# Attention scores over 64 rows per head in alternating halves of the array, values to 64 partitions per key head

### What is the reference?

```python
q = rope(q)                                   # x1, x2 = the two halves of a head's 64 values
k = rope(k)
qb = q.reshape(b, nb, ATT_BLOCK, ATT_KV_HEADS, grp, ATT_HD)      # nb = 8 blocks of 128, grp = 4
kb = jnp.concatenate([kp[:, :-2], kp[:, 1:-1], kp[:, 2:]], axis=2)   # three blocks of keys
vb = jnp.concatenate([vp[:, :-2], vp[:, 1:-1], vp[:, 2:]], axis=2)
sc = jnp.einsum('bnqhgd,bnkhd->bnhgqk', qb, kb).astype(jnp.float32) * (ATT_HD ** -0.5)
# then: band mask, softmax with a sink logit per head, and the sum over vb
```

### What was edited?

Every head's 64 values now stand in their natural order, two neighbouring heads of the same key head per tile of `q_a`. A score product takes 64 rows of the array, rows 0 to 63 for even heads of a group and 64 to 127 for odd ones; both halves of `km[kv]` hold the keys of key head `kv`. A value product has 64 columns of weights and writes 64 partitions, 0 to 63 for key head 0 and 64 to 127 for key head 1, and the two key heads take turns, except after the last block, where `last_values` does each key head in one go. The rotation multiplies with the sine in four pieces of 32 rows in place of two of 64. `vs` is half as wide, its memset is gone, and TensorE's loop over the blocks is unrolled.

```diff
             def scores(i, kv):
                 for a in range(GRP):
-                    mm = pe.matmul(ps[:, 2 + a, 0:3 * P], qs[:, a, :], span(km[kv], i * P, 3 * P), start=True, stop=True)
+                    rows = slice(64 * (a % 2), 64 * (a % 2) + 64)
+                    mm = pe.matmul(ps[:, 2 + a, 0:3 * P], qs[rows, 2 * kv + a // 2, :], km[kv][rows, i * P:i * P + 3 * P],
+                                   start=True, stop=True)
                 mm.then_inc(s_done, 1)
...
+            def value_part(bank, kv, j):
+                mine = slice(64 * kv, 64 * kv + 64)
+                return pe.matmul(ps[mine, bank, :], vs[:, kv, j, :], pT[kv][:, j, :], start=j == 0, stop=j == 2)
+
             def values(i):
...
-                for kv in range(2):
-                    for j in range(3):
-                        mm = pe.matmul(ps[:, 6, :], vs[:, kv, j, :], pT[kv][:, j, :],
-                                       start=kv == 0 and j == 0, stop=kv == 1 and j == 2)
+                for j in range(3):
+                    for kv in range(2):
+                        mm = value_part(6, kv, j)
...
-            with pe.Fori(1, CH // 2) as it:
-                for b in range(2):
-                    attention_block(2 * it + b, 2 * it + (U_GATE + b), (U_GATE + b) % 2, 2 * it + (b - 1))
+            for i in range(2, CH):
+                attention_block(i, U_GATE + i, (U_GATE + i) % 2, i - 1)
...
+            def rotate_heads(n, bank, term, even, j):
+
+                dve.wait_ge(unit_done, n + 1)
+                for r in (32, 0, 96, 64):
+                    to, of = slice(r ^ 32, (r ^ 32) + 32), slice(r, r + 32)
+                    dve.tensor_tensor(term[to, :], slot(bank)[of, :], sinr[of, :], ALU.mult).then_inc(att_term, 1)
+                dve.tensor_tensor(even, slot(bank), cosr[:, :], ALU.mult).then_inc(evac, 1)
+                dve.wait_ge(att_term, 4 * j + 4)
+                dve.wait_ge(evac, n + 1)
...
-                dve.tensor_tensor(km[r % 2][rows, P:P + TOK], kc2[rows, :], rot2[rows, :], ALU.add).then_inc(kmask_done, 1)
+            for kv in range(2):
+                of = slice(64 * kv, 64 * kv + 64)
+                for to in (slice(0, 64), slice(64, P)):
+                    dve.tensor_tensor(km[kv][to, P:P + TOK], kc2[of, :], rot2[of, :], ALU.add).then_inc(kmask_done, 1)
```

More of the change, by code:

```diff
@@ L226, in block_program @@
         qs = at("qs", [P, QA, P], F32, offset=AT_BLO + 19 * KB)
-        vs = at("vs", [P, 2, 3, P], F32, offset=AT_BLO + 21 * KB)
+        vs = at("vs", [P, 2, 3, 64], F32, offset=AT_BLO + 21 * KB)
         p0 = at("p0", [P, GRP, 3 * P], F32, offset=AT_P0)
@@ L281, in block_program @@
         rope_ready, rot_term, rotated = sem("rope_ready"), sem("rot_term"), sem("rotated")
+        att_term = sem("att_term")
         k_turned, k_nat, v_turned, v_nat = sem("k_turned"), sem("k_nat"), sem("v_turned"), sem("v_nat")
@@ L948, in last_values @@
                 for j in range(3):
-                    mm = pe.matmul(ps[:, 0, :], vs[:, kv, j, :], pT[kv][:, j, :],
-                                   start=kv == 0 and j == 0, stop=kv == 1 and j == 2)
+                    mm = value_part(0, kv, j)
                 return mm
@@ L1870, in retention_head @@
                     scale_rope(1)
-                    rotate_q(n, q_a[:, 0, :], 2 * h + 2)
+                    rotate_heads(n, 2 * (U_RET % 2), v_t, q_a[:, 0, :], 0)
+                    dve.tensor_tensor(q_a[:, 0, :], q_a[:, 0, :], v_t[:, :], ALU.add).then_inc(rotated, 1)
+                    dve.wait_ge(rotated, 2 * h + 3)
                 else:
@@ L1892, in _ @@
                 n = U_ATT + j
-                rotate(n, 2 * (n % 2), rot2, q_a[:, j, :], 2 * RH + j)
+                rotate_heads(n, 2 * (n % 2), rot2, q_a[:, j, :], j)
                 dve.tensor_tensor(q_a[:, j, :], q_a[:, j, :], rot2[:, :], ALU.add).then_inc(rotated, 1)
@@ L1901, in _ @@
                     dve.memset(vpad[:, CH + 1, :], 0.0).then_inc(pads, 1)
-                    dve.memset(vs[:, :, :, :], 0.0).then_inc(pads, 1)
             n = U_ATT + QA
[L1904 to L1908, removed]
-                dve.tensor_tensor(km[r % 2][rows, P:P + TOK], kc2[rows, :], rot2[rows, :], ALU.add).then_inc(kmask_done, 1)
+            rotate_heads(n, 2 * (n % 2), rot2, kc2[:, :], QA)
+            dve.wait_ge(pads, 4)
+            for kv in range(2):
+                of = slice(64 * kv, 64 * kv + 64)
+                for to in (slice(0, 64), slice(64, P)):
+                    dve.tensor_tensor(km[kv][to, P:P + TOK], kc2[of, :], rot2[of, :], ALU.add).then_inc(kmask_done, 1)
             dve.wait_ge(kmask_done, 4)
@@ L2173, in _ @@
                     pool.wait_ge(va_nat, 1)
-                    pool.wait_ge(pads, 5)
-                    pool.tensor_copy(vs[:, 0, :, 0:64], vpad[:, bass.ds(i, 3), 0:64])
-                    pool.tensor_copy(vs[:, 1, :, 64:128], vpad[:, bass.ds(i, 3), 64:128]).then_inc(vs_done, 1)
+                    pool.wait_ge(pads, 4)
+                    pool.tensor_copy(vs[:, 0, :, :], vpad[:, bass.ds(i, 3), 0:64])
+                    pool.tensor_copy(vs[:, 1, :, :], vpad[:, bass.ds(i, 3), 64:128]).then_inc(vs_done, 1)
             with pool.Fori(0, KT // 2) as i:
@@ L2202, in _tables @@
     for half in (64, 32):
+        sign = np.where(p % (2 * half) < half, 1.0, -1.0)[:, None]
         inv = (np.float32(10000.0) ** (-np.arange(half, dtype=np.float32) / np.float32(half))).astype(np.float32)
         ang = (pos[None, :] * inv[p % half][:, None]).astype(np.float32)
-        sign = np.where(p < 64, 1.0, -1.0)[:, None]
         rope += [np.cos(ang), np.sin(ang) * sign]
@@ L2214, in _tables @@
     return mats, grids, cols, rope, band
-def _pairs(lead):
-    return [64 * h + 32 * part + d for part in range(2) for h in lead for d in range(32)]
 def kernel(**inputs):
@@ L2264 @@
         mix += [m[h:h + 1] for m in ret] + [gr_units[2 * h:2 * h + 2]]
-    q_order = [c for i in range(QA) for c in _pairs((i, GRP + i))]
-    mix += [units(q_a[:, q_order]), units(k_a[:, _pairs((0, 1))]), units(v_a), units(gate_a)]
+    mix += [units(q_a), units(k_a), units(v_a), units(gate_a)]
     o_order = [64 * hd + d for i in range(QA) for hd in (i, GRP + i) for d in range(64)]
```

### What did one profiled run look like?

The page is one execution under the profiler, slowest core; times in us unless marked ns, Lnnn a source line. Parts: engine busy times, 40 slices in busy tenths (PEclk is TensorE's granted clock), DMA queues, the critical chain, the costliest instruction groups (busy, mean ns, idle before and its releaser), DMA issues. The chain is left out here.

```text
span 2094.0 us, 26033 instructions
## 1 busy us (share of the span) xinstructions
PE 2048.4 (98%) x9240; PEld 1669.6 (80%) x9240; DVE 1317.5 (63%) x1469; ACT 731.7 (35%) x975; POOL 899.5 (43%) x564
## 2 busy tenths in 40 slices
PE   8999999989999999999999999999999999999997
PEld 7888888877877888888877668888888888877876
DVE  7766666677776443543755546457866666677775
ACT  5433333343334311211134445324433333333432
POOL 0243433478995221221211112253343434479992
PEclk8999999999999999999999999999999999999998
DMA  3233232464343111112111114341322332373532
GB/s 134 96 111 105 91 114 95 150 226 161 132 160 134 58 61 51 50 60 70 65 47 41 40 50 151 131 148 72 124 97 100 110 105 91 134 272 129 196 97 81
DMA packets 106862, 227.25 MB, mean 109 GB/s; under 512 B 9392, under 2 KB 30000, under 8 KB 106800
## 3 DMA queue, kind: packets, MB, share of 16 engines
q1 hardware_dynamic: 75680, 175.14, 24.6%
q10 hardware_dynamic: 31120, 51.29, 7.1%
HBM read 165.05 MB, written 61.34 MB: 108 GB/s over the span
## 5 line engine op out<-in xcount | busy, mean ns | idle before, releaser
L2026 POOL TENSOR_TENSOR w_lo<-stage,w_hi 128x1024 fp32r<-128x1024 f32 x54 | 142.5, 2638 | 434.7 <-ACT w_hi L997 434.7
L1615 DVE SCALAR_TENSOR_TENSOR x<-ps,x 128x512 f32<-128x512 f32 x280 | 186.9, 685 | 109.1 <-PE ps L668 107.5
L599 PE MATMUL ps<-a_hi,w_hi 128*128 128x512 f32 x752 | 253.2, 404 | 0.7 <-DVE a_lo L1967 0.7
L599 PE MATMUL ps<-a_hi,w_lo 128*128 128x512 f32 x752 | 242.8, 390 | 0.0
L599 PE MATMUL ps<-a_lo,w_hi 128*128 128x512 f32 x752 | 242.6, 390 | 0.0
L2041 POOL TENSOR_TENSOR gb<-gb,rstd 128x512 f32<-128x512 f32 x42 | 92.4, 2200 | 322.5 <-DVE gb L1547 302.5
L599 PEld LDWEIGHTS ps<-a_hi,w_lo 128*128 128x128 f32 x752 | 141.4, 188 | 29.9
L599 PEld LDWEIGHTS ps<-a_lo,w_hi 128*128 128x128 f32 x752 | 141.7, 188 | 29.5
L599 PEld LDWEIGHTS ps<-a_hi,w_hi 128*128 128x128 f32 x752 | 140.4, 188 | 29.8 <-DVE a_lo L1967 1.1
L668 PE MATMUL ps<-t_hi,hi 128*128 128x512 f32 x352 | 140.4, 399 | 11.6 <-DVE x L1615 7.2
L668 PE MATMUL ps<-t_lo,hi 128*128 128x512 f32 x352 | 138.4, 393 | 0.0
(11 more groups left out here) (312 smaller groups left out, 4649.9 us busy)
## 6 DMA issues: line engine op xcount, KB each, us to landing
stage<-wstream SPq DMA_DIRECT2D x56, 512.0 KB, 3.3
b_spill<-diff SPq DMA_DIRECT2D x88, 256.0 KB, 3.6
st_a<-win SPq DMA_DIRECT2D x42, 512.0 KB, 3.4
st_b<-win SPq DMA_DIRECT2D x42, 512.0 KB, 4.0
t_lo<-b_spill SPq DMA_DIRECT2D x40, 512.0 KB, 7.6
b_spill<-rawv SPq DMA_DIRECT2D x66, 256.0 KB, 4.1
a_lo<-b_spill SPq DMA_DIRECT2D x30, 512.0 KB, 5.6
x<-xT SPq DMA_DIRECT2D x16, 512.0 KB, 6.7
```

Source lines behind the costliest of these rows:

```text
L599: mm = pe.matmul(ps[:, bank, :], w[0:r, k, :], mv[0:r, k, HALF * half:HALF * half + HALF], start=first and part == 0, stop=final and part ...
L1615: dve.scalar_tensor_tensor(out=x[:, m, part], in0=ps[:, bank, :], scalar=0.5, in1=x[:, m, part], op0=ALU.mult, op1=ALU.add).then_inc(xacc, 1)
L2026: pool.tensor_tensor(w_lo[:, parity, :, :], stage[:, parity, :, :], f32(w_hi[:, parity, :, :]), ALU.subtract).then_inc(wlo_done, 1)
```

### How fast was the old version?

| what | value |
| --- | --- |
| median of 3 runs | 2096.09 us (2095.52 to 2096.39) |
| the profiled execution's own time | 2095.77 us |
| its span | 2094.0 us |
| PE busy, share of the span | 2048.4 us, 98% |
| VectorE (DVE), ScalarE (ACT), GpSimd (POOL) busy | 1317.5, 731.7, 899.5 us |
| 1090 to 1250 us, inside the attention: PE, DVE, ACT, POOL busy of 160 us | 160.00, 80.69, 65.83, 25.24 us |
| granted TensorE clock in that stretch, as a share of full speed | 1.00 |

### Did it help?

Change in run time: -1.4%.

| what | before | after |
| --- | --- | --- |
| median of 4 runs | 2096.24 us (2095.52 to 2103.74) | 2067.10 us (2064.92 to 2075.71) |
| ratio, 95% interval | | 0.9857 (0.9826 to 0.9889) |
| span of the profiled execution | 2094.0 us | 2065.9 us |
| first scores to first product behind the attention | 1063.07 to 1257.02, 193.95 us | 1065.94 to 1229.69, 163.75 us |
| PE busy in that stretch | 192.91 us | 162.33 us |

A forecast was written before the change was run, and what follows sets the result against it. The prediction took TensorE to bound the attention. Scores -15, values -15, mode changes +8 and rotation waits +3.4 summed to -19 us, so 2077 us, with a range of 2064 to 2100 us.

The forecast's parts named there:

- TensorE bounds the stage: In the attention, TensorE is busy for all 160 us at full clock; shortening its work there shortens the kernel.
- The softmax chain: Inside the attention, it has no slack after a block's second scores, but its accompanying work keeps its length: nothing new.
- How much overlaps: In the attention's products, scores shrink from 8 slots to 5 and values from 12 to 7, 15 us less each.
- in order: In the array's halves, products run side by side in order, one product's second pass overlapping the next's first.
- The changes of mode: In the attention, each change between whole and split array costs 0.2 us, five a block, 8 us back.
- The rotations: Ahead of the attention, VectorE gains two 1.23 us pieces per rotation, and TensorE's waits add 3.4 us.
- The wait at the first scores: At the attention's start, additions into km end at 1061.4 against first scores at 1063.07, costing 0.8 us more.
- The one at the banks of q: Ahead of the attention, two longer rotations are 4.9 us, so TensorE waits about 2.6 us for q's first-tile banks.
- The sum: For the whole kernel, -15 - 15 + 8 + 3.4 = -19 us, so 2077 us.
- case of full overlap: In the attention, scores and values are both halved, giving 2069 us; no separate chance was given.

### Why was the prediction right, and which terms were off?

**The main cause.** The kernel took 2067.1 us in place of 2096.2 because products in different halves of TensorE's array run side by side at an unchanged pace each. Each fp32 product is two passes (two records in the trace), and passes in the same half start 0.32 us apart for scores and 0.43 us for values; call that distance a slot. Eight score passes of a group take four slots, and twelve value passes of a block take six. That is 16 x 1.28 + 7 x 2.57 = 38.5 us less streaming in a stretch that TensorE bounds (busy 192.9 of 193.95 us before). With all score products in the lower half and everything else as changed, a group took 2.77 us in place of 1.49 and the attention 183.67 us in place of 163.75. With the scores split and the values on the whole array the attention took 180.05 us, so the two parts bring 13.9 and 16.3 us. With the loop unrolled alone it took 193.99 us against 193.95.

**TensorE bounds the stage: right but for one wait.** Of 38.5 us less streaming, 30.2 arrived in the stretch, and the other 8.3 are gaps of TensorE. The softmax chain was forecast to cost nothing new, though it has no slack after a block's second scores. It cost 0.56 us, once: in the first block TensorE waited for VectorE's normalisation before it turned the result (starts 0.79 us apart in place of 0.23). With the scores all in one half, where the group before took 1.28 us longer, that wait was not there, and the attention took 19.9 us more in place of 20.5. In the seven later blocks the chain cost nothing.

**How much overlaps: mis-sized.** The prediction assumed, without a row that showed it, that passes start in strict order, with the second pass of one product beside the first of the next. That makes 5 slots of 8 for scores and 7 of 12 for values, 15 + 15 us less. Measured are 4 and 6, 20.5 + 18.0 us less. What failed is "in order": with the score products of two heads in the lower half followed by two in the upper, a group still took 1.49 us, and with all values of one key head ahead of the other's they took eight slots (3.63 us), where starts in order would need eleven. By the Trainium skill, TensorE: Matmul & The Clock Gate, section What overlaps and what doesn't, multiplications start and end strictly in the order of the program. The eight slots differ from that for starts, and the measurement decides; the ends in the trace are modelled, so their order stays open. The Trainium skill's other rule, in TensorEngine Tiling (Array Packing), Key Properties, that different tiles load and multiply in parallel, agrees with the pairs of weight loads every 0.43 us.

**The changes of mode: right.** A change from whole to split array or back, or between the two ways of splitting, was forecast at 0.2 us and all of them at 8 us. The stretch leaves 38.5 - 30.2 = 8.3 us; less the wait of 0.56 us that is 7.7 us for 43 changes, 0.18 us each. With the scores split and the values whole the same reckoning gives 6.0 us for 32, 0.19 us each. Both are remainders, but one block read from start to start says the same: 0.56 us for three changes (the last section has the numbers). The Trainium skill's rule, in TensorEngine Tiling (Array Packing), Key Properties, that a change of mode drains the engine agrees with these gaps.

**The rotations: right in kind, twice too large.** Four sine pieces of 32 rows in place of two of 64 make each rotation two pieces longer on VectorE. The forecast was that TensorE waits 2.6 us for the banks of the first attention tile of q and 0.8 us at the first scores, 3.4 us in all; both waits came, and together the way to the first scores grew by 1.65 us. The wait at the first scores was near its forecast (0.63 us idle). The one at the banks of q was 0.58 us idle and not 2.6, because the first of two longer rotations was made good before the second began. In the kernel before, two VectorE instructions between them ran beside GpSimd's split (its computing of the low part of the weights), and took 2.62 us (the addition into `q_a`) and 2.06 us (the product into `y_ret`):

```profile
1011.00 2.40 POOL L2026 TENSOR_TENSOR w_lo<-stage,w_hi 128x1024 fp32r<-128x1024 f32 x1 [7.06 <-ACT w_hi L997]
1011.86 2.62 DVE L1814 TENSOR_TENSOR q_a<-q_a,v_t 128x1024 f32<-128x1024 f32 x1
...
1020.94 2.40 POOL L2026 TENSOR_TENSOR w_lo<-stage,w_hi 128x1024 fp32r<-128x1024 f32 x1 [7.54 <-ACT w_hi L997]
...
1022.36 2.06 DVE L1881 SCALAR_TENSOR_TENSOR y_ret<-k_b,par,g_r 128x1024 f32<-128x1024 f32 x1
```

In the changed kernel VectorE is 2.5 us later there, measured from the last retention product, GpSimd's splits have ended (1014.63 and 1024.56), and the same two took 1.23 and 1.28 us: 2.2 of the 2.5 us came back. With two pieces per rotation in place of four, everything else as changed, the way from the last retention product to the first scores fell from 56.51 to 54.94 us. The kernel's own time could not show a difference of that size.

**The sum.** -38.5 + 8.3 + 1.65 = -28.6 us against spans that differ by 28.1 us; since the 8.3 us are what the stretch leaves, this checks only that little changed elsewhere. The forecast was -19 us: 8.5 us of overlap too little and 1.8 us of waits at the rotations too much, with 0.56 us of wait for the softmax at nothing. Its case of full overlap, 2069 us, lies 2 us above what was measured.

### What carries over to other kernels?

Where a product contracts or fills only 64 of 128 partitions, do not pad with zeros: give the two halves of the array to different products. Read the gain from the distance between starts, since the record of each product keeps its length. Count 0.2 us for every change between whole and split array, and keep split work together. In this kernel the second half found its work up to four passes ahead, so interleave runs that are longer. A few microseconds lost on an engine with slack can come back at its next collision with another engine, as 2.2 of 2.5 us did here, so look at what runs beside it before adding such delays up.

### What did the runs show of the hardware?

- TensorE starts passes of one half of the array past waiting passes of the other: six passes of one key head followed by six of the other took 3.63 us, eight slots of 0.43 us and the gap at the change of mode. The seventh pass began beside the third. Scores of heads in the order 0, 2, 1, 3 cost nothing against 0, 1, 2, 3 (1.49 us both).
- A VectorE instruction that reads SBUF (the core's working memory) twice stood still while GpSimd's 2.40 us split ran: the addition that takes 1.23 us alone took 2.62 us, and it ended 1.1 us after the split did. The product of one PSUM and one SBUF input beside a split (1021.10, `k_b`) kept its 1.22 us. The Trainium skill, SBUF — State Buffer, section SBUF: two separate sides, says that such a pair shares a port under an exclusive lock; the trace agrees, since 1013.40 (the split's end) plus one addition is within 0.2 us of 1014.48.
- Two successive changes, values split and then scores split another way, cost no more than others: 0.56 us of gaps for three changes (4.87 us from the last gate product before the values, 1131.00, to the second one after the scores, 1135.87, less 3.85 us of streaming and 0.46 us that these distances had before).
